# Order of work in a fused gMLP and S5 decoder block on eight cores: value rows, S5 groups, gate tiles and first-tile set-up

### What does this kernel compute?

```python
def reference(x, ...):                       # x: (32, 2048, 1024) float32
    xn = rmsnorm(x, norm_gain)
    proj = einsum('bsd,dc->bsc', xn, w_in)   # (B, S, 6144)
    u_a, v_a, z_a, x_b, z_b, g_a, g_b = split(proj)   # 1024,1024,1024,512,512,1024,1024
    # mixer A: per chunk of 128 positions and per head of 128 channels
    v = layernorm(gelu(v_a))
    mixed = einsum('hts,bcshd->bcthd', tril(a_spatial), v) + bias
    y_a = einsum(gelu(u_a) * mixed * silu(z_a), w_a_down)
    # mixer B: h_t = Abar h_{t-1} + Bbar u_t (complex, 32 groups of 64 states), y = Re(C h) + D u
    y_b = s5_scan(x_b, lambda, dt, b, c, d_skip)
    p, q = split(einsum(gelu(y_b), w_glu))
    y_b = einsum(p * sigmoid(q) * silu(z_b), w_b_down)
    h = x + einsum(sigmoid(g_a) * y_a + sigmoid(g_b) * y_b, w_out)
    return rmsnorm(h, final_gain)
```

### What was edited?

The constants and the sequence of blocks:

```diff
-       + list(range(BLK_GA, BLK_GA + 4)) + [BLK_ZB, BLK_ZB + 1] + list(range(BLK_AD, BLK_AD + 4))
-       + [BLK_GB, BLK_GB + 1, BLK_GB + 2] + [BLK_GLU + 2, BLK_GLU, BLK_GLU + 3, BLK_GLU + 1] + [BLK_GB + 3]
-       + list(range(BLK_BD, BLK_BD + 4)) + list(range(BLK_WO, BLK_WO + 4)))
+       + list(range(BLK_GA, BLK_GA + 4)) + [BLK_ZB, BLK_ZB + 1] + [BLK_GB, BLK_GB + 1] + list(range(BLK_AD, BLK_AD + 4))
+       + [BLK_GB + 2] + [BLK_GLU + 2, BLK_GLU, BLK_GLU + 3, BLK_GLU + 1] + [BLK_BD, BLK_BD + 1, BLK_GB + 3]
+       + [BLK_BD + 2, BLK_BD + 3] + list(range(BLK_WO, BLK_WO + 4)))
...
+    tgb = P.sbuf("tgb", [128, 4, ST], BF16)
+    b_tgb = [Buf() for _ in range(4)]
+    gbt = lambda ct: (tgb[:, ct, :], b_tgb[ct]) if ct < 4 else (tga[:, ct, :], b_tga[ct])
...
-        w_calc(0)
-        w_calc(1)
-        w_calc(2)
-        w_calc(3)
...
-    stage_of = lambda gp: gp % 3 if gp < 24 else gp % 2
+    stage_of = lambda gp: gp % 3 if gp < 20 else gp % 2
```

`w_calc` is 32 operations on GpSimd (products for the S5 input tables); `w_outs` transposes them on TensorE. `ws_group` and `s5_unit` now take their four banks from `sb["b"]` (2 in tiles 1 to 15, 0 in tile 0). The order within a tile:

```diff
         for ct in range(4):
             xtile("xb", ct, 4 + ct)
         if st > 0:
+            o_final(st - 1, 2)
             o_final(st - 1, 3)
...                                            # V rows, v_norm(0..2)
         if st == 0:
-            pm["g"] = itertools.chain(spatial_setup(), gw, w_outs(), gv)
-        if st > 0:
-            s5_first()
-            ws_group([0, 1])
-        units = [(0, 0), (0, 1), (1, 0), (1, 1)]
-        for ct in range(8):
-            xtile("u", ct, (4, 5, 4, 5, 6, 7, 4, 5)[ct])
-            if ct == 1:
-                v_norm(3)
-            if st > 0 and ct < 4:
-                s5_unit(*units[ct])
...
-        if st > 0:
-            ws_group([2, 3])
-        for ct in range(8):
-            xtile("za", ct, (6, 7, 4, 5)[ct % 4])
-            if ct % 2 == 1:
-                if st > 0:
-                    s5_unit(2 + ct // 4, ct // 2 % 2)
...
+            gs = spatial_setup()
+            next(gs)
+            for j in range(L):
+                w_calc(j)
+            pm["g"] = itertools.chain(gs, gw, gv, w_outs())
...                                            # u, za, ga, zb of tile 0 in their old order
+        else:
+            s5_first()
+            for ct in range(8):
+                xtile("u", ct, (0, 1, 0, 1, 6, 7, 0, 1)[ct])
+                if ct == 1:
+                    v_norm(3)
+                    ws_group([0, 1])
+                    s5_unit(*units[0])
+                if ct > 1 and ct % 2 == 1:
+                    s5_unit(*units[ct // 2])
...
+            for ct in range(8):
+                xtile("za", ct, free[ct % 4])          # free = (6, 7, 0, 1)
+                if ct == 3:
+                    ws_group([2, 3])
+                if ct >= 3 and ct < 7:
+                    s5_unit(*units[ct + 1])
...
+            for ct in range(8):
+                xtile("ga", ct, free[ct % 4])
         for h in range(8):
-            bk = h % 4
-            if st > 0 and h == 0:
-                xtile("ga", 0, 6)
-                xtile("ga", 1, 7)
+            bk = sb["b"] + h % 4
...                                            # mixing of head h, two VectorE operations
-            if st > 0 and h < 6:
-                xtile("ga", h + 2, 4 + h % 4)
-        for ct in range(4 if st > 0 else 0):
-            xtile("zb", ct, 4 + ct)
+            if st > 0:
+                if h < 4:
+                    xtile("zb", h, free[h])
+                else:
+                    xtile("gb", h - 4, free[h - 4])
+            elif h % 2 == 1:
+                xtile("gb", h // 2, 4 + h // 2)
...                                            # AD; tile 0 now loads tile 1's x and xT in it
-        for ct in range(4):
-            xtile("gb", ct, 4 + ct % 4)
...                                            # T steps, gb 4 and 5, GLU
-        for ct in (6, 7):
-            xtile("gb", ct, 4 + ct % 4 - 2)
+        xtile("gb", 6, 4)
         for ct in range(8):
             bk = ct
+            if ct == 4:
+                xtile("gb", 7, 5)
...                                            # BD tile ct
...                                            # WO
-            if C > 0:
+            if C in (1, 2):
                 o_final(st, C - 1)
```

More of the change, by code:

```diff
@@ L580, in build_program @@
     slot_of = lambda gp: gp % NR0 if gp < NBLK else (gp + NR0) % NR
-    stage_of = lambda gp: gp % 3 if gp < 24 else gp % 2
+    stage_of = lambda gp: gp % 3 if gp < 20 else gp % 2
     def stage_loads():
-        while ld["st"] < NBLK and ld["st"] < ld["next"] + (3 if ld["st"] < 24 else 2):
+        while ld["st"] < NBLK and ld["st"] < ld["next"] + (3 if ld["st"] < 20 else 2):
             gp = ld["st"]
@@ L721, in wide @@
                    reads=[b_ring[slot]] + sbufs(k), writes=[b_bank[pb + hf]])
+    sb = {"b": 0}
     def ws_group(Gs):
+        base = sb["b"]
         for G in Gs:
@@ L729, in ws_group @@
                         op("pe", lambda e, G=G, s=s, ri=ri, j=j, c0=c0: e.matmul(
-                            bank(s)[:, c0:c0 + NB], lhsT=WS[32 * s:32 * s + 32, G, j, ri, :],
+                            bank(base + s)[:, c0:c0 + NB], lhsT=WS[32 * s:32 * s + 32, G, j, ri, :],
                             rhs=ub[32 * s:32 * s + 32, G, NB * j:NB * j + NB],
                             start=(j == 0), stop=(j == L - 1), tile_position=(32 * s, 0), skip_group_check=True),
-                           reads=[b_ub[G], b_ws], writes=[b_bank[s]])
+                           reads=[b_ub[G], b_ws], writes=[b_bank[base + s]])
     def s5_unit(G, hf):
@@ L737, in s5_unit @@
         uc = 2 * G + hf
-        src = psA[:, 0:2048].rearrange("p (s g r c) -> p g r s c", s=4, g=2, r=2)[:, G % 2, :, 2 * hf:2 * hf + 2, :]
-        sb_bufs = [b_bank[2 * hf], b_bank[2 * hf + 1]]
+        base = sb["b"]
+        src = psA[:, 512 * base:512 * base + 2048].rearrange("p (s g r c) -> p g r s c", s=4, g=2, r=2)[:, G % 2, :, 2 * hf:2 * hf + 2, :]
+        sb_bufs = [b_bank[base + 2 * hf], b_bank[base + 2 * hf + 1]]
         bc4 = lambda a: a[:, q0:q0 + 2, 1:NB + 1].unsqueeze(1).to_broadcast([128, 2, 2, NB])
@@ L829, in tile_evict @@
         elif kind in ("ga", "gb"):
-            op("act", lambda e: e.activation(out=tga[:, ct, :], in_=bank(bk), func=AF.Tanh, scale=0.5),
-               reads=[b_bank[bk]], writes=[b_tga[ct]])
+            tg, b_tg = gbt(ct) if kind == "gb" else (tga[:, ct, :], b_tga[ct])
+            op("act", lambda e: e.activation(out=tg, in_=bank(bk), func=AF.Tanh, scale=0.5),
+               reads=[b_bank[bk]], writes=[b_tg])
     KIND = {"u": BLK_U, "za": BLK_ZA, "xb": BLK_XB, "zb": BLK_ZB, "ga": BLK_GA, "gb": BLK_GB}
@@ L863, in xtile @@
                 ld["cap"] = max(ld["cap"], ld["done"] + 3)
-                pump({"xb": 3, "u": 3, "za": 2}.get(kind, 0))
+                pump({"xb": 3, "u": 2, "za": 2}.get(kind, 0))
         for ct in range(4):
@@ L887, in build_program @@
                 op("pool", lambda e, uc=uc: e.memset(carry[:, :, 2 * uc:2 * uc + 2], 0.0), writes=[b_carry[uc]])
+        units = [(G, hf) for G in range(4) for hf in range(2)]
+        free = (6, 7, 0, 1)
+        sb["b"] = 2 if st > 0 else 0
         if st == 0:
-            pm["g"] = itertools.chain(spatial_setup(), gw, w_outs(), gv)
-        if st > 0:
-            s5_first()
-            ws_group([0, 1])
-        units = [(0, 0), (0, 1), (1, 0), (1, 1)]
-        for ct in range(8):
-            xtile("u", ct, (4, 5, 4, 5, 6, 7, 4, 5)[ct])
-            if ct == 1:
-                v_norm(3)
-            if st > 0 and ct < 4:
-                s5_unit(*units[ct])
-            if st > 0 and nxt and ct >= 2 and ct < 6:
-                x_load(st + 1, ct - 2, True)
-        if st > 0:
-            ws_group([2, 3])
-        for ct in range(8):
-            xtile("za", ct, (6, 7, 4, 5)[ct % 4])
-            if ct % 2 == 1:
-                if st > 0:
-                    s5_unit(2 + ct // 4, ct // 2 % 2)
[L909 to L913, removed]
+            gs = spatial_setup()
[4 more added lines that the diff above has]
+            for ct in range(8):
+                xtile("u", ct, (4, 5, 4, 5, 6, 7, 4, 5)[ct])
+                if ct == 1:
+                    v_norm(3)
+            for ct in range(8):
+                xtile("za", ct, (6, 7, 4, 5)[ct % 4])
             pump(1000)
@@ L928, in build_program @@
                     s5_unit(3, ct)
+        else:
+            s5_first()
+            for ct in range(8):
+                xtile("u", ct, (0, 1, 0, 1, 6, 7, 0, 1)[ct])
+                if ct == 1:
+                    v_norm(3)
+                    ws_group([0, 1])
+                    s5_unit(*units[0])
+                if ct > 1 and ct % 2 == 1:
+                    s5_unit(*units[ct // 2])
+                if nxt and ct >= 2 and ct < 6:
+                    x_load(st + 1, ct - 2, True)
+            for ct in range(8):
+                xtile("za", ct, free[ct % 4])
[3 more added lines that the diff above has]
+                    s5_unit(*units[ct + 1])
+                if ct % 2 == 1 and nxt:
```

(31 more changed lines are left out.)

### What did one profiled run look like?

The page is one execution under the profiler, slowest core; times in us unless marked ns, Lnnn a source line. Parts: engine busy times, 40 slices in busy tenths (PEclk is TensorE's granted clock), DMA queues, the critical chain, the costliest instruction groups (busy, mean ns, idle before and its releaser), DMA issues.

```text
span 2472.0 us, 44562 instructions; the slowest of 8 cores (2457.3 to 2472.0 us)
## 1 busy us (share of the span) xinstructions
PE 2236.6 (90%) x14190; PEld 1038.9 (42%) x14190; DVE 1406.3 (57%) x2565; ACT 816.9 (33%) x1190; POOL 811.1 (33%) x1349
## 2 busy tenths in 40 slices
PE   4488799999998999999899999989999998999997
PEld 1243244444444444444444444444444444444443
DVE  6672463656647365664736566473656647364663
ACT  4454242333324233232423323242333324233322
POOL 2241051422515142251514225151422516042341
PEclk9687799999999999999999999999999999999999
DMA  9478856556566665656666565766656565665642
GB/s 291 162 227 254 278 174 207 198 167 213 164 193 195 195 210 174 206 146 226 195 197 201 175 205 148 225 194 201 205 167 213 149 231 180 209 201 167 215 139 86
DMA packets 137936, 480.93 MB, mean 195 GB/s; under 512 B 15728, under 2 KB 15856, under 8 KB 133616
## 3 DMA queue, kind: packets, MB, share of 16 engines
q1 hardware_dynamic: 98352, 340.94, 43.9%
q10 hardware_dynamic: 29664, 103.56, 14.1%
q0 software_dynamic: 9696, 33.59, 3.4%
HBM read 425.57 MB, written 52.46 MB: 193 GB/s over the span
## 4 chain that ended last, share of the span: by engine, by line
PE 65%; DVE 18%; POOL 6%; issue 5%; ACT 2%; DMA 2%; DVEq 1%; POOLq 0%; ACTq 0%; SPq 0%
PE psA L698 44%; PE psA L719 15%; DVE s5b L752 6%; POOL s5b L756 2%; POOL s5b L757 2%; DVE psA L746 2%; DVE s5b L745 2%; PE psA L975 2%; DVE junk L1029 2%; DMA ring<-wall 1%; PE psA L983 1%; DVE gusz L822 1%; DVE psA L747 1%; DVE psA L748 1%; PE psA L729 1%
## 5 line engine op out<-in xcount | busy, mean ns | idle before, releaser
L698 PE MATMUL psA<-xnT,ring 128*128 128x512 bf16 x5120 | 1179.1, 388 | 57.1 <-DVE scr L306 30.2
L698 PEld LDWEIGHTS psA<-xnT,ring 128*128 128x128 bf16 x5120 | 500.6, 100 | 667.4 <-issue 132.5
L830 ACT ACTIVATE tga<-psA 128x512 bf16<-128x512 f32 x256 | 152.6, 597 | 572.7 <-PE psA L698 494.2
L1014 POOL TENSOR_TENSOR szb<-junk,szb 128x512 bf16<-128x512 bf16 x64 | 73.7, 1152 | 694.7 <-PE psA L698 622.8
L719 PE MATMUL psA<-ring,vn 128*128 128x512 bf16 x1024 | 232.7, 386 | 20.2 <-ACT ring L596 13.3
L756 POOL TENSOR_TENSOR s5b<-s5b,EC 128x512 f32<-128x512 f32 x128 | 164.3, 1283 | 235.8 <-DVE s5b L752 220.7
L1011 DVE SCALAR_TENSOR_TENSOR junk<-th,psA 128x512 bf16<-128x512 bf16 x64 | 44.0, 688 | 329.3 <-PE psA L698 326.3
L698 PE MATMUL psA<-gusz,ring 128*128 128x512 bf16 x1024 | 228.1, 384 | 2.0 <-DVE gusz L944 1.9
L632 ACT ACTIVATE junk<-xin 128x1024 bf16<-128x1024 f32 x124 | 130.7, 1054 | 294.5 <-DVE xin L793 293.6
L719 PE MATMUL psA<-ring,xnT 128*128 128x512 bf16 x1024 | 226.6, 383 | 0.0
L752 DVE TENSOR_TENSOR_SCAN s5b<-RHO,carry,psA 128x128 f32<-128x128 f32 x512 | 204.0, 461 | 20.7 <-DVE psA L748 11.3
(11 more groups left out here) (121 smaller groups left out, 2302.9 us busy)
## 6 DMA issues: line engine op xcount, KB each, us to landing
ring<-wsc SPq DMA_DIRECT2D x480, 512.0 KB, 5.1
xin<-x ACTq DMA_DIRECT2D x124, 512.0 KB, 10.6
y<-scr POOLq DMA_DIRECT2D x64, 512.0 KB, 7.1
scr<-xT ACTq DMA_DIRECT2D x62, 512.0 KB, 10.9
ring<-wsc SPq DMA_DIRECT2D x120, 256.0 KB, 6.5
ring<-wall SPq DMA_DIRECT2D x24, 1024.0 KB, 10.6
wsc<-ring SPq DMA_DIRECT2D x32, 512.0 KB, 11.0
xin<-wall SPq DMA_DIRECT2D x8, 1024.0 KB, 12.0
```

The source lines that it names most:

```text
L698: op("pe", lambda e, k=k, lt=lhs(k), rt=rhs(k): e.matmul(bank(bk), lhsT=lt, rhs=rt, start=(k == 0), stop=(k == nk - 1)), reads=bufs(k), wr ...
L830: op("act", lambda e: e.activation(out=tga[:, ct, :], in_=bank(bk), func=AF.Tanh, scale=0.5), reads=[b_bank[bk]], writes=[b_tga[ct]])
```

### How long did it take before?

| | before |
|---|---|
| median of 3 runs | 2463.9 us (2463.43 to 2469.71) |
| profiled execution: time, span | 2473.8 us, 2472.0 us |
| TensorE (matmul) busy | 2236.6 us, 90% |
| VectorE busy | 1406.3 us, 57% |
| ScalarE busy | 816.9 us, 33% |
| GpSimd busy | 811.1 us, 33% |
| mean DMA rate | 195 GB/s |
| mean granted TensorE clock, median of a die's cores | 0.967 and 0.959 |
| span by core | 2457.3 to 2472.0 us |

### What was predicted before the run?

The prediction took TensorE, busy for 90% of the span, to bound the kernel. It subtracted 90 us of waits, 15 us of clock and 15 us in tile 0: 2464 - 90 - 15 - 15 = 2344 us, range 2310 to 2395 us.

### Faster or slower?

Change in run time: -5.3%.

| | before | after |
|---|---|---|
| median | 2465.51 us (4 runs) | 2335.34 us (4 runs, 2333.91 to 2640.07) |
| ratio of times, 95% interval | | 0.9468 (0.9449 to 0.9487) |
| profiled execution: time, span | 2473.8, 2472.0 us | 2336.45, 2334.9 us |
| TensorE busy | 2236.6 us, 90% | 2173.8 us, 93% |
| mean granted TensorE clock, median of a die's cores | 0.967, 0.959 | 0.974, 0.974 |

The change makes the kernel 130 us faster.

A forecast was written before the change was run, and what follows sets the result against it.

The forecast's parts named there:

- this sum: Tiles 1 to 15: ten and twelve projection tiles (17.3, 20.8 us) against about 18.5 us of units and products nearly close both waits.
- the first of these meetings has hardly any slack: Between the two S5 groups: the wait should all but close, ten tiles taking TensorE 17.3 us, with hardly any slack.
- Waits in tiles 1 to 15: TensorE's waits for scans, head mixing and value rows: 6 us saved of 7 us per tile, 90 us in all.
- 1 us was held back for waits that would reappear: Tiles 1 to 15: of 7 us of waits per tile, 1 us kept for what reappears, so 6 us saved.
- The clock: Granted clock dips in stretches with such waits; fewer of them should return about 1 us per tile, 15 us.
- Tile 0: Moving GpSimd's table products from ahead of the value rows opens most of a 30.2 us wait; 15 us counted.
- The reading of the wait: Tile 0: the single 30.2 us wait is GpSimd's queue, table products ahead of value rows' operations, though its row names VectorE.
- the weights' DMA and casts: End of tile 0 waits for the weights' DMA, so only 15 us counted from the move of the products.
- The sum: Whole kernel: 2464 us less 90 for waits, 15 for clock and 15 for tile 0 gives 2344 us.

### Why was the prediction right, and which of its terms were off?

The forecast was 2344 us with a range of 2310 to 2395 us; the kernel took 2335.34 us.

The main cause is the distance in TensorE's program between an S5 group and the matmuls that need the same PSUM banks again. VectorE takes 4.2 us for an S5 unit and TensorE 1.73 us for a projection tile. With eight tiles between the two groups TensorE had to wait for the fourth unit; with ten it meets it on time. Moving the second group alone back to eight tiles made the kernel 2421 us, 86 us slower, with 53.4 us of waits for the scans where 6.9 had been. Bringing the head mixing nearer to the second group (seven tiles instead of twelve) cost 72 to 79 us, in two runs. The forecast had this sum right, also that the first of these meetings has hardly any slack: in tiles 1 to 15 no wait for the scans is left.

1. *Waits in tiles 1 to 15: 6 us per tile forecast, 7.5 us measured.* The trace of before had about 7 us per tile, and 1 us was held back for waits that would reappear. None did. The waits on the S5 scans, on the value rows and on the last merge went down by 112 us. What the value rows (22.9 us) and the last merge (6.8 us) have in it is read from the trace alone; no run put them back.

2. *The clock: 1 us per tile forecast, 1.6 to 2.1 measured.* The time between the end of tile 0 and the end of tile 15 fell by 144.4 us on the slowest cores, 32 us more than the waits; on the die with the higher clock before it fell by 138.3 us, 24 us more than the waits. The mean granted clock of that part rose from 0.98 to 1.00. Before, a stretch of 5 us of unbroken matmuls, 1 us behind a 3.46 us wait, was granted 0.67, so partly 1.2 GHz; with the second group put back, 10 us around a 3.03 us wait were granted 0.66, and 46.5 us of waits came with another 30 us. With the heads brought nearer, 51.5 us of waits came with only another 11 us: ten waits of 3.2 us and more were followed by matmuls at half clock and five were not. The Trainium skill, "TensorE: Matmul & The Clock Gate", section "What's actually happening", describes TensorE's clock as gated to half after idling and restored by sustained work. The traces agree on both, but not every wait of this length brought the lower clock. The forecast took its 1 us only from the dips in stretches with such waits; the matmul rows right behind a wait carry the price, and they give more.

3. *Tile 0: 15 us saved forecast, 7 to 11 us lost.* This was the step that failed, in its sign. The reading of the wait was right: TensorE stood 30.2 us ahead of the first u tile mostly because GpSimd's table products stood ahead of the value rows' small operations. With the products alone put back, the u tiles began at 84.3 us instead of 63.5 and the kernel took 2347 us, 12 us more. The move of the products is thus worth 12 us with the pieces as changed. But something else in the tile took more than that back. What the forecast passed over is the other half of the change in that tile: two pieces instead of three per u tile, and the transposes last. The output tables are then made in round trips between the za tiles, where VectorE makes a product, TensorE multiplies it, and the next step waits for both. TensorE waited 31.4 us there in four waits (9.7 us before), and S5 began at 154.8 us, 7.6 us later than before (in the mean of the eight cores 156.3 against 145.7 us). With the products in their old place, the kernel took 2347 us with the new pieces and 2326 us with all of tile 0 in its old order, so that half of the change costs 21 us there; which part the order and which the rate has in it stays open. These are the waits of the changed kernel in TensorE's timeline:

```profile
63.54 3.57 PE L697 MATMUL psA<-xnT,ring 128*128 128x512 bf16 x8 [9.30 <-DVE scr L309]
101.39 0.66 PE L494 MATMUL psA<-scr,xin 128*128 128x64 f32 x2 [18.73 <-DVE scr L472]
114.27 0.66 PE L494 MATMUL psA<-scr,xin 128*128 128x64 f32 x2 [5.99 <-DVE scr L472]
124.68 0.41 PE L494 MATMUL psA<-scr,xin 128*128 128x64 f32 x2 [3.36 <-DVE scr L472]
134.77 0.41 PE L494 MATMUL psA<-scr,xin 128*128 128x64 f32 x2 [3.35 <-DVE scr L472]
```

   and this is what they leave of the stretch from 100 to 150 us, in which TensorE is at 0.68 of its clock and the DMA engines move 64 GB/s:

```profile
100.00:150.00 50.00, 33.64 (x136) 22.49 (x140) 17.32 (x51) 15.77 (x30) 0.96 (x1) 0.68 0.21 64
```

   With tile 0 wholly in its old order and the other tiles as changed, the kernel took 2325.9 us, 8 to 9 us less. With the old order and rate of the pieces alone it took 2331.8 us: then the transposes wait for the products, which now come later (5.8 and 8.3 us). The end of tile 0 also waits for the weights' DMA and casts, as forecast, but the gain was gone before that: S5 itself began late. Over the four variants of tile 0, in means of the eight cores, an S5 start at 146.4, 152.4, 156.3 and 166.8 us went with an end of the tile at 282.7, 291.6, 293.6 and 306.9 us. From one to the other it is 136 to 140 us each time. So the gate tiles and loads placed otherwise in tile 0, which come behind the start of S5, carry little of the loss (136.3 us with the old tile, 137.3 us with the changed one), although TensorE now waits 14.7 us for the weights of one gate tile there. They were not put back alone.

4. *The sum.* Forecast: 90 + 15 + 15 = 120 us. Measured in the two profiled spans: 112 + 32 - 7 = 137 us; on the other die 114 + 24 - 11 = 127 us. That the forecast came within 9 us is partly luck: the 22 us missed in tile 0 were made up by 22 us more from the waits and 9 to 17 us more from the clock. The range did not need it, since the waits alone give 2464 - 112 = 2352 us.

5. *What was not part of it.* VectorE waited for the stores at the final scaling; with the scaling of the third row block put back to its old place VectorE waited 60.7 us for the stores and the kernel took 2335.2 us, the same.

### What carries over to other kernels?

Where one engine makes something in units for another, write down both paces and count the work of the second engine between the place that hands over a buffer and the place that needs it back; two tiles of distance decided here. Price such a wait by its own length and by the rows behind it: between the ends of the first and the last tile, 46.5 us of 3 us waits ahead of the second S5 group cost 77 us, and 51.5 us of such waits ahead of the heads cost 62 us. A wait taken away in a set-up phase is gained only if the next engine's chain is ready as well: follow the chain to the end of the phase before counting it.

### What did the runs show that was not expected?

- Short waits left the clock alone. In the kernel before, TensorE waited about 1.6 and 0.7 us at the heads in each tile; in the seven tiles from 362 to 1238 us, the 10 us from the first of these waits on were granted 1.00 each time. The totals fit this: the 46.5 us of 3 us waits alone, put back by moving the second group, came with another 30 us, and the kernel before had the same 46.5 us, 65 us of waits of at most 1.9 us besides, and only 24 to 32 us beyond its waits. No run had short waits alone; the one that was to show it produced waits of 3.2 us.
- VectorE's products for its own S5 tables were slower while GpSimd worked beside them. VectorE's timeline in the kernel before:

```profile
101.96 1.23 DVE L306 TENSOR_TENSOR scr<-ES 128x1024 f32<-128x1024 f32 x1
103.29 1.23 DVE L306 TENSOR_TENSOR EC<-scr 128x1024 f32<-128x1024 f32 x1
```

  and after, with GpSimd's products at the same time:

```profile
81.32 1.56 DVE L309 TENSOR_TENSOR scr<-ES 128x1024 f32<-128x1024 f32 x1
82.98 1.87 DVE L309 TENSOR_TENSOR EC<-scr 128x1024 f32<-128x1024 f32 x1
```

  With the products put back ahead of the value rows, the six operations of this size were at 1.22 to 1.23 us again. GpSimd's own 128x512 products went from 1.04 to as much as 1.83 us. The Trainium skill, "SBUF — State Buffer", section "Who interferes with whom", says that a VectorE instruction with two SBUF inputs contends with a GpSimd instruction that reads SBUF; the runs agree on that. Five of the six 128x1024 operations of VectorE got 0.23 to 0.64 us longer (the first took 1.22 us), less than the 1.04 us that one of GpSimd's 128x512 operations takes undisturbed. The six operations of this size and the six of 128x512 took 3.5 us more in all, so they can be a part, but not the whole, of why S5 came 7.6 us late.
